# Opening loads of a transformer block: two weight slots and three tiles of x, each moved by one DMA

## What was changed

The first weight slot, xT 0, xT 1, the second weight slot and xT 2 are each loaded by one DMA of 512 KB, in this order, with one semaphore each. The semaphores of pieces go. The conversions and the matmuls keep their pieces and their order; they wait for the whole tile. `x_done`, `X_CUTS` and `HALVED` still set the pieces of the conversions. `load(0)` and `load(1)` are the helper's `sp.dma_start(raw(n), w_slots[n]).then_inc(raw_in[RAW_AT[n]], 16)`, with no wait in these two cases.

```diff
--- before.py
+++ after.py
@@ -34,8 +34,6 @@
 WO_WHOLE = 3
 X_CUTS = (0, 2 * P, 4 * P, 6 * P, SEQ)
 FIRST_CUTS = len(X_CUTS) - 1
-X_LOADS = ((0, 2 * P), (2 * P, 4 * P), (4 * P, SEQ))
-LOAD_OF_CUT = (0, 1, 2, 2)
 HALVED = (1, 2)
 
 
@@ -434,11 +432,8 @@
 
         x_in = [sem(f"x_in{t}") for t in range(TT)]
         raw_in = [sem(f"raw_in{s}") for s in range(RAW_BASE + RAW_EXT)]
-        xT_in = {k: sem(f"xT_in{k}") for k in range(1, KT)}
-        xT_part = [sem(f"xT_part{i}") for i in range(len(X_LOADS))]
-        xT_half = {k: sem(f"xT_half{k}") for k in HALVED}
-        w_second = sem("w_second")
-        w_first, first_hi, first_v = sem("w_first"), sem("first_hi"), sem("first_v")
+        xT_in = [sem(f"xT_in{k}") for k in range(KT)]
+        first_hi, first_v = sem("first_hi"), sem("first_v")
         gains_in, gates_in, real_in, consts_in = sem("gains_in"), sem("gates_in"), sem("real_in"), sem("consts_in")
         x_own_in, g_ffn_in, out_in = sem("x_own_in"), sem("g_ffn_in"), sem("out_in")
         const_set, cols_set = sem("const_set"), sem("cols_set")
@@ -1121,20 +1116,18 @@
             act.dma_start(g_mix_col[:], g_mix).then_inc(gains_in, 16)
             act.wait_ge(cols_set, 1)
             act.activation(stat[:, 1, TT:TT + 1], eps_col[:], ACT.Sqrt)
-            act.wait_ge(w_first, 16)
+            act.wait_ge(raw_in[RAW_AT[0]], 16)
             act.activation(parts(0)[0][:, 0:BLOCK], raw(0)[:, 0:BLOCK], ACT.Copy).then_inc(first_hi, 1)
             act.wait_ge(gains_in, 16)
             for c in range(1, FIRST_CUTS):
-                x_hi(0, slice(X_CUTS[c], X_CUTS[c + 1]), xT_part[LOAD_OF_CUT[c]])
-            act.wait_ge(raw_in[RAW_AT[0]], 16)
+                x_hi(0, slice(X_CUTS[c], X_CUTS[c + 1]), xT_in[0])
             act.activation(parts(0)[0][:, BLOCK:], raw(0)[:, BLOCK:], ACT.Copy).then_inc(hi_set, 1)
             x_hi(1, slice(0, HALF), xT_in[1])
-            x_hi(1, slice(HALF, SEQ), xT_half[1])
-            act.wait_ge(w_second, 16)
+            x_hi(1, slice(HALF, SEQ), xT_in[1])
+            act.wait_ge(raw_in[RAW_AT[1]], 16)
             act.activation(parts(1)[0][:, 0:BLOCK], raw(1)[:, 0:BLOCK], ACT.Copy).then_inc(first_hi, 1)
             x_hi(2, slice(0, HALF), xT_in[2])
-            x_hi(2, slice(HALF, SEQ), xT_half[2])
-            act.wait_ge(raw_in[RAW_AT[1]], 16)
+            x_hi(2, slice(HALF, SEQ), xT_in[2])
             act.activation(parts(1)[0][:, BLOCK:], raw(1)[:, BLOCK:], ACT.Copy).then_inc(hi_set, 1)
             for k in range(3, KT):
                 x_hi(k, slice(0, SEQ), xT_in[k])
@@ -1423,7 +1416,7 @@
 
             early = slice(0, X_CUTS[1])
             dve.wait_ge(gains_in, 16)
-            dve.wait_ge(xT_part[0], 16)
+            dve.wait_ge(xT_in[0], 16)
             dve.tensor_scalar(actT_hi[:, 0, early], xT[:, 0, early], g_mix_col[:, 0:1], None, ALU.mult).then_inc(first_v, 1)
             dve.wait_ge(first_hi, 1)
             dve.tensor_tensor(parts(0)[1][:, 0:BLOCK], raw(0)[:, 0:BLOCK], parts(0)[0][:, 0:BLOCK].bitcast(F32),
@@ -1978,20 +1971,11 @@
 
             tiles = x.rearrange("(t p) d -> t p d", p=P)
 
-            sp.dma_start(raw(0)[:, 0:BLOCK], w_slots[0][:, 0:BLOCK]).then_inc(w_first, 16)
-            for c, (first, end) in enumerate(X_LOADS):
-                sp.dma_start(xT[:, 0, first:end], x_by_dim[:, 0, first:end]).then_inc(xT_part[c], 16)
-            sp.dma_start(raw(0)[:, BLOCK:], w_slots[0][:, BLOCK:]).then_inc(raw_in[RAW_AT[0]], 16)
-            for k in range(1, KT):
-                if k in HALVED:
-                    sp.dma_start(xT[:, k, 0:HALF], x_by_dim[:, k, 0:HALF]).then_inc(xT_in[k], 16)
-                    sp.dma_start(xT[:, k, HALF:], x_by_dim[:, k, HALF:]).then_inc(xT_half[k], 16)
-                else:
-                    sp.dma_start(xT[:, k, :], x_by_dim[:, k, :]).then_inc(xT_in[k], 16)
+            load(0)
+            for k in range(KT):
+                sp.dma_start(xT[:, k, :], x_by_dim[:, k, :]).then_inc(xT_in[k], 16)
                 if k == 1:
-                    sp.dma_start(raw(1)[:, 0:BLOCK], w_slots[1][:, 0:BLOCK]).then_inc(w_second, 16)
-                elif k == 2:
-                    sp.dma_start(raw(1)[:, BLOCK:], w_slots[1][:, BLOCK:]).then_inc(raw_in[RAW_AT[1]], 16)
+                    load(1)
                 elif k in (3, 5):
                     load((k + 1) // 2)
             sp.dma_start(G_raw[:], w_gates).then_inc(gates_in, 16)
```

## What the kernel has to compute

```python
h = rms_norm(x, g_mix)            # x is 1024 x 1024
proj = h @ w_in                   # columns qa, ka, va, fa, qb, kb, vb, ib, fb, ob, ga, gb
va = va.reshape(B, S, FOX_HEADS, FOX_HEAD_DIM)
```

## Baseline

| | |
|---|---|
| median of 3 runs | 388.46 us (388.28 to 411.56) |
| the profiled execution | 388.64 us, its span 386.8 us |
| spans of the 8 cores in it | 386.0 to 386.8 us, granted clock 0.999 to 1.0 |
| PE busy | 381.1 us, 99% of the span |
| DVE, ACT, POOL busy | 258.0, 211.5, 67.1 us |
| bytes read | 77.17 MB, 201 GB/s over the span |
| chain that ended last | PE 93%, DVE 2%, DMA 2%, ACT 1% |

### One profiled run, no edit

How to read it: one execution, slowest core, us unless ns; L and a number is a source line. 1 busy time by engine, 2 the same in 40 slices (tenths; PEclk the granted TensorE clock), 3 DMA queues, 4 the chain that set the end, 5 groups by cost and what they waited for, 6 DMA issues and landing times.

```text
span 386.8 us, 5059 instructions; the slowest of 8 cores (386.0 to 386.8 us)
## 1 busy us (share of the span) xinstructions
PE 381.1 (99%) x1968; PEld 310.6 (80%) x1968; DVE 258.0 (67%) x314; ACT 211.5 (55%) x266; POOL 67.1 (17%) x59
## 2 busy tenths in 40 slices
PE   7999999999999999999999999999999999999997
PEld 6888868888888889888887879987557888888885
DVE  2650032555999214869348878478778999999973
ACT  3666751711222352304276776377559998787850
POOL 0142560020203112396006530100000000000000
PEclk9999999999999999999999999999999999999999
DMA  7999823226110204650315677999999999999931
GB/s 168 288 327 339 256 97 129 94 60 112 55 54 20 81 9 164 212 143 1 114 52 205 229 224 257 284 297 312 329 332 332 335 330 356 318 325 328 353 106 54
DMA packets 29735, 78.15 MB, mean 202 GB/s; under 512 B 9044, under 2 KB 10300, under 8 KB 29712
## 3 DMA queue, kind: packets, MB, share of 16 engines
q1 hardware_dynamic: 23272, 76.31, 60.2%
q10 hardware_dynamic: 5912, 0.95, 1.8%
q0 software_dynamic: 528, 0.57, 0.5%
HBM read 77.17 MB, written 0.59 MB: 201 GB/s over the span
## 4 chain that ended last, share of the span: by engine, by line
PE 93%; DVE 2%; DMA 2%; ACT 1%; issue 0%; SPq 0%; ACTq 0%
PE PS L526 8%; PE PS L528 8%; PE PS L527 8%; PE PS L1010 5%; PE PS L1008 5%; PE PS L1009 5%; PE PS L539 4%; PE PS L540 4%; PE PS L541 4%; PE PS L617 4%; PE PS L882 4%; PE PS L625 4%; PE PS L618 4%; PE PS L871 3%; PE PS L873 3%; PE PS L872 3%
## 5 line engine op out<-in xcount | busy, mean ns | idle before, releaser
L507 DVE TENSOR_TENSOR W_lo<-W_raw,W_hi 128x1024 fp32r<-128x1024 f32 x103 | 122.7, 1233 | 38.2 <-ACT W_hi L1106 37.9
L1106 ACT ACTIVATE W_hi<-W_raw 128x1024 fp32r<-128x1024 f32 x112 | 115.0, 1056 | 60.5 <-PE PS L528 19.5
L526 PE MATMUL PS<-W_hi,actT_hi 128*128 128x512 f32 x128 | 50.2, 392 | 0.0
L528 PE MATMUL PS<-W_hi,actT_lo 128*128 128x512 f32 x128 | 49.8, 389 | 0.0
L527 PE MATMUL PS<-W_lo,actT_hi 128*128 128x512 f32 x128 | 49.8, 389 | 0.0
L507 POOL TENSOR_TENSOR W_lo<-W_raw,W_hi 128x1024 fp32r<-128x1024 f32 x9 | 25.2, 2800 | 93.4 <-ACT W_hi L1106 93.3
L1008 PE MATMUL PS<-W_hi,h_hi 128*128 128x512 f32 x80 | 32.0, 401 | 0.0
L1010 PE MATMUL PS<-W_hi,h_lo 128*128 128x512 f32 x80 | 31.2, 390 | 0.0
L1009 PE MATMUL PS<-W_lo,h_hi 128*128 128x512 f32 x80 | 31.1, 389 | 0.0
L528 PEld LDWEIGHTS PS<-W_hi,actT_lo 128*128 128x128 f32 x128 | 24.0, 188 | 5.1
L527 PEld LDWEIGHTS PS<-W_lo,actT_hi 128*128 128x128 f32 x128 | 24.0, 188 | 4.8
(11 more groups left out here) (255 smaller groups left out, 680.4 us busy)
## 6 DMA issues: line engine op xcount, KB each, us to landing
W_raw<-w_slots SPq DMA_DIRECT2D x124, 512.0 KB, 10.3
xT<-x_by_dim SPq DMA_DIRECT2D x5, 512.0 KB, 12.0
X_first<-x SPq DMA_DIRECT2D x5, 512.0 KB, 17.0
X_more<-x SPq DMA_DIRECT2D x3, 512.0 KB, 19.7
xT<-x_by_dim SPq DMA_DIRECT2D x5, 256.0 KB, 7.8
W_raw<-w_slots SPq DMA_DIRECT2D x4, 256.0 KB, 7.9
rstd_bc<-rstd_row ACTq DMA_DIRECT2D x1, 512.0 KB, 4.1
x_own<-x SPq DMA_DIRECT2D x1, 512.0 KB, 11.8
```

What stands on the lines that cost most here:

```text
L507: return engine.tensor_tensor(lo, raw(n), hi.bitcast(F32), ALU.subtract)
L526: pe.matmul(PS[:, t, :], actT_hi[:, k, tok], hi[:, cols], start=k == 0, stop=False)
L528: last = pe.matmul(PS[:, t, :], actT_lo[:, k, tok], hi[:, cols], start=False, stop=k == KT - 1)
L1106: act.activation(parts(n)[0], raw(n), ACT.Copy).then_inc(hi_set, 1)
```

## On the chip

The kernel now needs 1.2% more time.

| | before | changed |
|---|---|---|
| median | 389.70 us (6 runs) | 394.17 us (6 runs, 393.52 to 394.53) |
| the profiled execution | 388.64 us, span 386.8 us | 394.51 us, span 392.7 us |
| spans of the 8 cores in it | 386.0 to 386.8 us | 389.4 to 392.7 us |
| PE busy | 381.1 us, 99% | 384.0 us, 98% |

The ratio is 1.0117, 95% interval [1.0086, 1.0148]: 4.5 us slower, outside the range forecast. The kernel before was measured again beside the changed one; its six executions took 388.28, 388.46, 388.52, 390.89, 392.09 and 411.56 us. In an execution such as the last, half of the cores show a lower granted clock whatever the kernel, and the ratios leave it out. Against 388.46 us, from which the forecast was counted, the changed kernel took 5.7 us more.

The account below looks back on a forecast made before the run. TensorE was taken to bound the kernel; landing 8.4, plus 0.5, 2.8 of matmuls and about 0.25 of waiting put the 9.40 us point at 11.9, 2.5 later: 391.0 us, range 389.5 to 393.2.

Parts of the forecast that it names:

- only the opening counts: Whole kernel: TensorE, busy 99% of the span, waits for data only in the opening; after 9.4 us only tenths of microseconds.
- a loss there reaches the end whole: Opening to end: a microsecond lost in the opening should reach the end almost whole.
- The landing of xT 0 at 8.4 us: Opening: all of xT 0, behind the whole slot 0, lands at 8.4 us, between 7.2 and 9.5.
- The sum: Opening: landing 8.4, plus 0.5, 2.8 for twelve matmuls, about 0.25 waiting: 11.9 us instead of 9.40, 2.5 later.
- the clock: Opening: TensorE, idle 4.7 to 8.9 us, falls from 2.4 to 1.2 GHz, adding 1.5 to 2 us; one in four.
- The premise under that step: Opening: TensorE's granted clock was 1.00 until now, so the question was whether it would fall from 2.4 GHz.
- the later loads have room to spare: After xT 0: later tiles are needed later and land with room to spare, so nothing was added for them.

## Review

### Why the prediction was wrong

The prediction said: TensorE bounds the kernel and waits for data only in the opening; with xT 0 (the first tile of x) loaded whole, behind a whole weight slot, its first real matmul comes later, twelve matmuls are pushed back, and the end moves by 2.5 us, to 391.0 (389.5 to 393.2). The kernel took 394.17 us, 4.5 us more than the median before, and 5.7 more than the 388.46 us from which the forecast was counted.

- **That only the opening counts, and that a loss there reaches the end whole: right.** From the first product of k = 1 to the end every core took 374.3 to 374.9 us, before and after.
- **The landing of xT 0 at 8.4 us, between 7.2 and 9.5: right in size for a middle core.** VectorE (the first to use it) started on it at 7.3 to 9.4 us over the eight cores, 8.5 in the middle.
- **The sum was made for a middle core, and the time is that of the slowest: a small miss.** On the last core the first real matmul stands at 9.9 us, and the 24 of xT 0 take 5.6 us at the high clock, so the products of the second tile of x (k = 1) could begin at about 15.5 us; before, the last core began them at 12.5. That is 3.0 us where 2.5 were forecast.
- **The step that failed is the clock.** The prediction named it, priced it at 1.5 to 2 us, gave it one chance in four, and left it out of the sum. It came on all eight cores. TensorE was idle for 2.9 to 4.6 us ahead of its first real matmul, and then 6 to 14 of the first matmuls were about 0.43 us apart and not 0.23, which is 1.2 GHz and not 2.4. (Before the change it was 0 to 4.) From the first matmul to k = 1 it took 7.0 to 8.4 us where 5.6 are enough: 1.4 to 2.8 us lost, 2.8 on the slowest core. The two terms give 3.0 + 2.8 = 5.8 us, and the span of the slowest core went from 386.8 to 392.7 us, by 5.9.
- **The premise under that step failed too.** The prediction took the clock to be up, by a granted 1.00 in the record, and asked whether it would fall. The distance of the matmuls says that it was often not up yet. Before the change six cores had no idle time at all between the dummy products (matmuls on ones that fill the time until data is there) and the first real matmul, and on three of the six the first four real matmuls were still at the low rate. The core whose trace was read was an exception: on it the dummy products had already gone over to the high rate.
- **That the later loads have room to spare: right for the time.** With slot 1, xT 1 and xT 2 alone loaded whole the ratio was 1.0003 [0.9977, 1.0030], though a core could wait 2.4 us for xT 1 at k = 1. In the changed kernel no core waited there.

The main cause is therefore the single load of xT 0. With slot 0 in halves and xT 0 whole the kernel was still 0.8% [0.26, 1.34] slower than before; with slot 0 whole and xT 0 in its pieces the ratio was 1.0016 [0.9982, 1.0050], both on one chip. With xT 0 whole, no matmul can start before 512 KB have landed rather than 128 KB. This costs twice: the landing itself, about 3.0 us, and the clock that TensorE lacks behind the gap, 1.4 to 2.8 us. That the second is a cost of its own is shown by the changed kernel with 21 dummy products instead of 9, on one chip: two cores of one execution, with data only 0.26 us apart and the same work, differed by 1.6 us through the clock alone, at k = 1 and at the end.

The low clock has two roots, and the runs do not say how much is due to each. In the one, the clock is not up yet when TensorE runs out of work: with 21 dummy products the step to the high rate came at about 4 to 7 us, and 9 of them end at about 5.3. In the other, idle time takes away a clock that was up: 2.24 us of it did so on the second of these two cores, and 2.42 us on a core of the kernel with only slot 1, xT 1 and xT 2 loaded whole. In the changed kernel the record has a fall on four cores and none on the other four, and the loss is of one size: 1.5 to 2.8 us on the ones, 1.4 to 2.7 on the others.

The size in the median is known only roughly. With 21 dummy products, a landing just as late and no low rate on any of eight cores in one traced execution, the kernel was 0.58% [0.28, 0.88] over the kernel before, where the changed one is 1.17% [0.86, 1.48]; but that was another chip, on which two cores alone set the time. On a chip where all eight could be the last the two stood at 0.86% [0.56, 1.16] and 1.12% [0.62, 1.62], and these intervals overlap, since single cores still lost the clock. About 2 us are the clock's there, if the two executions with no long core (391.67 and 392.08 us) are set against the changed kernel's 393.33 to 394.28.

### What to carry to other kernels

In this opening, what counted was the size of the first piece that work can start on. A larger first load is paid for at its landing on the slowest core, not the average one. Before pricing an idle gap on TensorE by its length, look at whether the engine has its clock ahead of it, from the distance of its matmuls and not from the recorded clock, and whether it will still have it behind; put that price into the sum when the gap grows from one microsecond to several. Nine dummy products that ended at 5.3 us, before data at 7.3 to 9.4, left all eight cores at the low rate; twenty-one, ending at 7.4 to 8.8, left one of sixteen there. They have to last until the clock is up, and until close to the landing on the latest core.

### What the runs showed of the hardware

- The clock's record does not show all of it. In the changed kernel the cores 0, 1, 3 and 6 have a mean granted clock of 1.000, and the rows of the opening say 1.00, while their matmuls were 0.43 us apart. The distance of matmuls, start to start, told the level on every core.
- A core begins at the low rate under a recorded 1.00. The dummy products were recorded 7 times in a microsecond and later 12 times; with 21 of them the step came at about 4 us on one core and about 7 us on another.
- Idle time ahead of the first real matmul and the rate behind it: all sixteen cores of the two traced executions of the changed kernel, idle for 2.5 us or more, had the low rate. Within one execution 1.96 us left a core at 2.4 GHz and 2.24 us did not; with slot 0 in halves 2.03 us left one there. But the idle time is not all that counts: with slot 0 whole and xT 0 in pieces two cores were at the low rate after 0.8 and 1.3 us, following dummy products that had themselves run at the low rate to their end, and before the change three cores were there with no idle time.
- The fall can come after the work has begun again: on one core the first four matmuls after 2.24 us of idle time were at full rate and the next ones at half, on another the first six after 2.42 us.
- The same whole load of 512 KB, issued at 1.17 us, had landed after 6.0 us on one core and after 8.1 on another of the same execution.
